# Joined HGRN2 products, decay rows spread by rounded products, and an earlier square in the down stage

**Profile.** One profiled execution on the slowest core, in us unless ns is written; L12 is line 12 of the kernel. 1 busy time (PEld: TensorE's weight loads), 2 busy tenths in 40 slices (PEclk: granted clock), 3 DMA queues, 4 the chain that ended last, 5 costly groups with the idle time before them and its releaser, 6 DMA issues.

```text
span 2381.3 us, 33028 instructions
## 1 busy us (share of the span) xinstructions
PE 2216.4 (93%) x12682; PEld 2105.6 (88%) x12682; DVE 1394.9 (59%) x2152; ACT 882.4 (37%) x1362; POOL 1175.8 (49%) x500
## 2 busy tenths in 40 slices
PE   4999989999989998999999999799999989999997
PEld 2899988889977898999989999697988879899997
DVE  4488666665564575785157777593747536554422
ACT  4432226411543526332262322543143434453222
POOL 4655555532343455655555544463323436565552
PEclk8999999999999999999999999899999999999999
DMA  7455654322322234554435566342222323333332
GB/s 275 142 195 201 221 205 133 115 71 76 96 92 83 89 107 150 195 194 153 130 131 202 198 203 240 125 133 88 71 89 81 106 67 111 124 124 124 126 122 70
DMA packets 95877, 324.93 MB, mean 136 GB/s; under 512 B 11136, under 2 KB 17536, under 8 KB 95232
## 3 DMA queue, kind: packets, MB, share of 16 engines
q1 hardware_dynamic: 88272, 313.06, 39.1%
q10 hardware_dynamic: 7472, 10.02, 1.2%
HBM read 318.84 MB, written 4.20 MB: 136 GB/s over the span
## 4 chain that ended last, share of the span: by engine, by line
issue 35%; PE 30%; POOL 28%; DVE 4%; ACT 2%; DMA 1%; POOLq 0%; DVEq 0%; SPq 0%; ACTq 0%
POOL wlo L652 28%; PE ps L685 7%; PE ps L687 7%; PE ps L686 7%; PE ps L887 2%; PE ps L835 1%; PE ps L836 1%; PE ps L837 1%; PE ps L971 1%; PE ps L1121 1%; PE ps L1123 0%; PE ps L1122 0%; PE ps L1098 0%; ACT whi L1197 0%; DMA pick<-in_pick 0%
## 5 line engine op out<-in xcount | busy, mean ns | idle before, releaser
L652 POOL TENSOR_TENSOR wlo<-raw,whi 128x1024 fp32r<-128x1024 f32 (+2 forms) x496 | 1175.6, 2381 | 1168.5 <-ACT whi L1197 1142.4
L1197 ACT CAST whi<-raw 128x1024 fp32r<-128x1024 f32 (+1 forms) x496 | 510.6, 1036 | 886.9 <-DMA raw<-in_w_f 420.7
L685 PE MATMUL ps<-h_hi,whi 128*128 128x384 f32 x2176 | 744.0, 342 | 11.4 <-DVE vb L1789 5.1
L687 PE MATMUL ps<-h_hi,wlo 128*128 128x384 f32 x2176 | 729.8, 335 | 0.0
L686 PE MATMUL ps<-h_lo,whi 128*128 128x384 f32 x2176 | 729.8, 335 | 0.0
L685 PEld LDWEIGHTS ps<-h_hi,whi 128*128 128x128 f32 x2176 | 410.5, 189 | 21.2 <-POOL wlo L652 8.1
L686 PEld LDWEIGHTS ps<-h_lo,whi 128*128 128x128 f32 x2176 | 410.8, 189 | 4.4 <-issue 1.0
L687 PEld LDWEIGHTS ps<-h_hi,wlo 128*128 128x128 f32 x2176 | 410.4, 189 | 0.0
L1768 DVE SCALAR_TENSOR_TENSOR mprod<-mrow,ps 128x1024 f32<-128x1024 f32 x208 | 253.3, 1218 | 7.4
L685 PE MATMUL ps<-act_hi,whi 128*128 128x384 f32 x704 | 240.0, 341 | 6.9 <-DVE vb L1789 3.5
L686 PE MATMUL ps<-act_lo,whi 128*128 128x384 f32 x704 | 238.7, 339 | 0.0
(11 more groups left out here) (295 smaller groups left out, 2742.4 us busy)
## 6 DMA issues: line engine op xcount, KB each, us to landing
raw<-in_w_f SPq DMA_DIRECT2D x192, 512.0 KB, 3.5
raw<-in_w_in SPq DMA_DIRECT2D x152, 512.0 KB, 3.5
mrow<-in_w_row SPq DMA_DIRECT2D x104, 512.0 KB, 4.4
raw<-in_w_down SPq DMA_DIRECT2D x64, 512.0 KB, 3.5
raw<-in_w_down SPq DMA_DIRECT2D x32, 384.0 KB, 3.2
raw<-in_w_branch SPq DMA_DIRECT2D x24, 512.0 KB, 3.4
raw<-in_w_mod SPq DMA_DIRECT2D x16, 512.0 KB, 6.5
raw<-in_w_out SPq DMA_DIRECT2D x16, 512.0 KB, 3.5
```

Source lines behind the costliest of these rows:

```text
L652: nc.gpsimd.tensor_tensor(wlo[s][:, 0:w], raw[s][:, 0:w], whi[s][:, 0:w].bitcast(F32), ALU.subtract).then_inc(w_split, 1)
L685: mm(out, hi_, xh[:, xc, :], start=start and n == 0, stop=False)
L687: last = mm(out, lo_, xh[:, xc, :], start=False, stop=stop and n == len(chunks) - 1)
L1197: act.copy(whi[s][:, 0:w], raw[s][:, 0:w]).then_inc(w_hi, 1)
```

**Timings so far.**

| what | value |
|---|---|
| time, median of three | 2397.89 us |
| the profiled execution's own time; its span | 2383.11 us; 2381.3 us |
| TensorE matmuls busy | 2216.4 us (93%) |
| TensorE weight loads busy (beside the matmuls) | 2105.6 us (88%) |
| VectorE busy | 1394.9 us (59%) |
| ScalarE busy | 882.4 us (37%) |
| GpSimd busy | 1175.8 us (49%) |
| HGRN2 of layer 0, 480 to 600 us: TensorE, VectorE, ScalarE busy | 117.47, 69.25, 22.90 us |
| two rounded products with 384 columns, start to start | 394.79 to 394.96 us, 0.17 us |
| VectorE `L1862` waiting for the square of `L1251`, all norms | 115.9 us |

**Reference program.**

```python
def _layer(x, mod, p, states):
    sh1, sc1, g1, sh2, sc2, g2, sh3, sc3, g3 = jnp.split(mod, N_MOD, axis=-1)
    x = _layernorm(ALPHA * x + 0.5 * g1 * _swiglu(_modulate(x, sh1, sc1), ...))
    y, new_states = _token_mixer(_modulate(x, sh2, sc2), p, states)
    x = _layernorm(ALPHA * x + g2 * y, ...)
    x = _layernorm(ALPHA * x + 0.5 * g3 * _swiglu(_modulate(x, sh3, sc3), ...))
    return x, new_states

def _hgrn2_scan(q, k, v, logf, state):      # run forward and backward, 4 heads of 128
    ...
    b = jnp.cumsum(logf, axis=2)
    e = b[:, :, :, None] - b[:, :, None, :]
    e = jnp.where(_causal(t)[:, :, None, None], e, -jnp.inf)
    att = jnp.einsum('bnthk,bnshk,bntshk->bntsh', q, k, jnp.exp(e))
    o = jnp.einsum('bntsh,bnshv->bnthv', att, v)
    ...

# mLSTM and SSD: a score matrix times a matrix of decays per head and direction
    dlog = jnp.where(_causal(t), bt[..., :, None] - bt[..., None, :] + it[..., None, :], -jnp.inf)
    seg = jnp.where(_causal(t), at[..., :, None] - at[..., None, :], -jnp.inf)
```

**Patch.** HGRN2: one group of twelve fp32 products per level serves both directions. ScalarE copies the keys of both into `y_hg`, each half block of tokens from its direction; the asks of both directions form one 128-column moving operand. VectorE's products by the decay take both directions in one operation, and its two predicated copies read banks 4 to 6, which are used at every level. The slots of the projections are redistributed.
Decay rows: VectorE splits `x_5` into a rounded part and a remainder, and two rounded products replace the fp32 one.
Down stage: the square of the block before is issued after the first of the three casts instead of after the third.
The array `keep` is made by two memsets in each layer instead of a load.

```diff
-SLOTS = {"hg": (10,) * 15 + (8,) * 3, ...
+SLOTS = {"hg": (10, 8) + (19,) * 7 + (8,) * 3, ...
...
+        WAY = NH * T
+        def crossed(a, first, *dims):
+            return bass.AP(tensor=a[:, 0, 0, 0:1].tensor, offset=a[:, 0, 0, 0:1].offset + first,
+                           ap=[list(a[:, 0, 0, 0:1].ap[0]), *(list(d) for d in dims)])
+        def asks_of(a, g, t, h):
+            return crossed(a, g * T + t * P + h, (WAY - h, 2), (2 * h, P // (2 * h)), (1, h))
+        def all_keys(a, h):
+            return crossed(a, 0, (WAY + h, 2), (2 * h, WAY // (2 * h)), (1, h))
+        def all_asks(a, h):
+            return crossed(a, h, (WAY - h, 2), (2 * h, WAY // (2 * h)), (1, h))
+        def before_asks(a, h):
+            return crossed(a, 0, (WAY + h, 2), (2 * h, WAY // (2 * h)), (0, h))
+        def behind_keys(a, h):
+            return crossed(a, h, (WAY - h, 2), (2 * h, WAY // (2 * h)), (0, h))
...
 # TensorE, hgrn
-                for j, (h, d) in enumerate(HG_LEVELS):
-                    pe.wait_ge(hg_u, max(j + 1, 2) + passed(hg_u))
-                    pe.wait_ge(hg_c, max(3, j + 2) + passed(hg_c))
+                fill(l, "hg", 1)
+                for j, h in enumerate(LEVELS):
+                    pe.wait_ge(hg_a, j + 1 + passed(hg_a))
+                    pe.wait_ge(hg_u, 2 + j + passed(hg_u))
+                    pe.wait_ge(hg_c, 3 + j + passed(hg_c))
                     for t in range(NT):
                         for g in range(NH):
-                            n = t * NH + g
-                            bank = (6, 4)[j % 2] + n // 8
-                            asks = qa[:, d, g, cols(t)].rearrange("p (b two h) -> p b two h", two=2, h=h)
-                            last = mm(ps[bank][:, n % 8 * 64:n % 8 * 64 + 64], kk[:, d, g, cols(t)],
-                                      asks[:, :, 1 - d, :], start=True, stop=True)
+                            last = mm(ps[4 + t][:, g * P:(g + 1) * P], y_hg[:, g, cols(t)], asks_of(qa, g, t, h),
+                                      start=True, stop=True)
                     last.then_inc(hg_m, 1)
-                    fill(l, "hg", 1 + j)
+                    fill(l, "hg", 2 + j)
...
 # TensorE, spread
-                mm(ps[bank][:, 0:T], ident[:, rr:rr + 1].to_broadcast([P, P]), x_5[:, :], start=True,
-                   stop=True).then_inc(pr_bc, 1)
+                row = picked[:, rr // 32, rr % 32:rr % 32 + 1].to_broadcast([P, P])
+                mm(ps[bank][:, 0:T], row, x5_hi[:, :], start=True, stop=False)
+                mm(ps[bank][:, 0:T], row, x5_lo[:, :], start=False, stop=True).then_inc(pr_bc, 1)
...
 # ScalarE, ffn (down stage)
                     for k in range(KTHIRDS):
                         ahead(l, first + k)
-                    if b:
-                        squared(2 * j, b - 1)
+                        if b and k == 0:
+                            squared(2 * j, b - 1)
...
 # ScalarE, hgrn
                 for slot in range(len(SLOTS["hg"])):
-                    fill_out(l, "hg", slot)
+                    j = slot - 1
+                    if slot:
+                        late_out(l, "hg", slot - 1)
+                    if 0 <= j < len(LEVELS):
+                        h = LEVELS[j]
+                        if j:
+                            act.wait_ge(hg_x, j + passed(hg_x))
+                        else:
+                            act.wait_ge(post, 8 + passed(post))
+                            act.wait_ge(hg_m, NT + passed(hg_m))
+                        act.copy(y_hg[:, :, :].rearrange("p g t -> p (g t)").rearrange(
+                            "p (b two h) -> p two b h", two=2, h=h), all_keys(kk, h)).then_inc(hg_a, 1)
+                    fill_out(l, "hg", slot, held=False)
...
 # VectorE, hgrn
-                for j, (h, d) in enumerate(HG_LEVELS):
+                for j, h in enumerate(LEVELS):
                     dve.wait_ge(hg_m, 3 + j + 1 + passed(hg_m))
-                    if d == 0:
-                        step.done()
...
-                    tt(qh[:, :, 1 - d, :], qh[:, :, 1 - d, :], whole(d), ALU.mult)
-                    tt(kh[:, :, d, :], kh[:, :, d, :], whole(1 - d), ALU.mult).then_inc(hg_u, 1)
...
+                    step.done()
+                    k_, f_ = all_keys(kk, h), behind_keys(fd, h)
+                    tt(k_, k_, f_, ALU.mult).then_inc(hg_x, 1)
+                    q_, f_ = all_asks(qa, h), before_asks(fd, h)
+                    tt(q_, q_, f_, ALU.mult).then_inc(hg_u, 1)
...
+                    got = banks8[:, 4:7, :].rearrange("p a b -> p (a b)").rearrange(
+                        "p (n d b h) -> p n d b h", d=2, n=NT * NH, h=h)
+                    for d in range(2):
+                        last = nc.vector.copy_predicated(
+                            dst[:, :, :, 1 - d, :], hmask[:, d, j:j + 1, :].to_broadcast([P, NT * NH, 64]).rearrange(
+                                "p n (b h) -> p n b h", h=h), got[:, :, d, :, :])
+                    last.then_inc(hg_c, 1)
...
 # VectorE, rows
+                s_(nc.vector.memset(keep[:, :, :].rearrange("p a b -> p (a b)"), 1.0))
+                s_(nc.vector.memset(keep[:, :, 0:1].rearrange("p a b -> p (a b)"), 0.0))
...
+                s_(cp(x5_hi[:, :], x_5[:, :]))
+                step(tt(x5_lo[:, :], x_5[:, :], x5_hi[:, :].bitcast(F32), ALU.subtract))
```

More of the change, by code:

```diff
@@ L136 @@
 SEQ = [sequence(l) for l in range(L)]
-SLOTS = {"hg": (10,) * 15 + (8,) * 3, "n0": (40, 40, 10, 6), "ml": (1,) * 8, "nm": (4, 1, 1), "si": (1,) * 6,
+SLOTS = {"hg": (10, 8) + (19,) * 7 + (8,) * 3, "n0": (40, 40, 10, 6), "ml": (1,) * 8, "nm": (4, 1, 1), "si": (1,) * 6,
          "sp": (1,) * 16, "n2": (6, 1, 1)}
@@ L166 @@
 TOTAL = {"br_a": 3, "br_hi": 8, "br_y": 3, "br_z": 12, "cv_t": 6, "act_done": 44,
-         "gate_t": 44, "gated": 44, "hg_c": 17, "hg_i": 1, "hg_k": 4, "hg_m": 17, "hg_p": 4, "hg_s": 4, "hg_t": 4,
-         "hg_u": 16, "ln_acc": 6, "ln_bc": 6, "ln_mean": 3, "ln_out": 24, "ln_rs": 3, "ln_s": 21, "ln_sq": 24, "ln_std": 3,
+         "gate_t": 44, "gated": 44, "hg_a": 7, "hg_c": 10, "hg_i": 1, "hg_k": 4, "hg_m": 10, "hg_p": 4, "hg_s": 4, "hg_t": 4,
+         "hg_u": 9, "hg_x": 7, "ln_acc": 6, "ln_bc": 6, "ln_mean": 3, "ln_out": 24, "ln_rs": 3, "ln_s": 21, "ln_sq": 24, "ln_std": 3,
          "ln_var": 3, "ln_x": 3,
@@ L175 @@
 LEVELS = (1, 2, 4, 8, 16, 32, 64)
-HG_LEVELS = tuple((h, d) for h in LEVELS for d in range(2))
 HG_STATES = ((0, 1), (1, 2), (0, 0), (1, 0))
-assert len(SLOTS["hg"]) == len(HG_LEVELS) + 4
+assert len(SLOTS["hg"]) == len(LEVELS) + 5
 def build(nc, ins, outs):
@@ L206, in build @@
         sgn = sb("sgn", [P, 1])
-        keep = sb("keep", [P, NT * C1])
+        picked = sb("picked", [P, 4, SH], F32R)
         pars = [sb(f"par{l}", [P, NPAR]) for l in range(L)]
@@ L249, in build @@
         (pos, hmask_in), _ = region(arena, ("pos", [P, KC, NL_TOK]), ("hmask_in", [P, 2, len(LEVELS), P // 2]))
-        (t_1, t_2, t_3, t_4, x_5, wb), g0 = region(
-            arena, *[(f"t_{i}", [P, NT, P]) for i in (1, 2, 3, 4)], ("x_5", [P, T]), ("wb", [P, P]))
+        (t_1, t_2, t_3, t_4, x5_hi, x5_lo, wb), g0 = region(
+            arena, *[(f"t_{i}", [P, NT, P]) for i in (1, 2, 3, 4)], ("x5_hi", [P, T], F32R), ("x5_lo", [P, T], F32R),
+            ("wb", [P, P]))
         (gates_a, y_hg, nyn0, nyn1, nsm), mix0 = region(
@@ L256, in build @@
         nyn = (nyn0, nyn1)
-        (ga, gb, r_w, r_e, r_u, r_n, cr, x_1, x_2, x_3, x_4, r_N, minit, coef, lastw, dlast), e1 = region(
+        keep, _ = at("keep", [P, NT, C1], g0 + (24 - GB) * T * 4 + NH * T * 4)
+        (ga, gb, r_w, r_e, r_u, r_n, cr, x_1, x_2, x_3, x_4, r_N, minit, coef, lastw, dlast, x_5), e1 = region(
             g0, *[(n, [P, T]) for n in ("ga", "gb", "r_w", "r_e", "r_u", "r_n")], ("cr", [P, NT, C1]),
             *[(n, [P, T]) for n in ("x_1", "x_2", "x_3", "x_4", "r_N")], ("minit", [P, NT]), ("coef", [P, 1]),
-            ("lastw", [P, 1]), ("dlast", [P, P]))
+            ("lastw", [P, 1]), ("dlast", [P, P]), ("x_5", [P, T]))
         (mq, mk, va, mo), e2 = region(
@@ L364, in build @@
         hg_u = signal("dve", "hg_u")
+        hg_x = signal("dve", "hg_x")
+        hg_a = signal("act", "hg_a")
         hg_m = signal("pe", "hg_m")
@@ L915, in inter @@
                     return last
-                pe.wait_ge(hg_u, 2 + len(HG_LEVELS) + passed(hg_u))
-                pe.wait_ge(hg_c, 3 + len(HG_LEVELS) + passed(hg_c))
+                pe.wait_ge(hg_u, 2 + len(LEVELS) + passed(hg_u))
+                pe.wait_ge(hg_c, 3 + len(LEVELS) + passed(hg_c))
                 clear("hg", 2, 3)
@@ L1160, in _ @@
             first_turn(U_MOD0 // 4 - 1)
-            pe.wait_ge(start_loads, 16 * (8 + L))
+            pe.wait_ge(start_loads, 16 * (7 + L))
             for l in range(L):
@@ L1207, in _ @@
             for dst, src in ((x, ins["x"]), (pos, ins["pos"]), (hmask_in, ins["hmask"]), (ident, ins["ident"]),
```

(36 more changed lines are left out.)

**Predicted.** The prediction took TensorE to bound the kernel where the change acts, busy 2216 of 2381 us. It summed 2397.9 - 21 (HGRN2) - 9 (decay rows) - 12 (down stage) = 2356 us, between 2334 and 2380.

**After the run.** Change in run time: -3.4%.

The changed kernel takes 2311.38 us (median of four, 2308.33 to 2315.92) against 2394.78 us (four runs of the kernel before, 2389.98 to 2403.89). The ratio is 0.966, interval 0.9633 to 0.9687: 83 us less. The forecast had the direction right and the size wrong: 2356 us, with 2334 as its lower bound.

The account below looks back on a forecast made before the run.

Parts of the forecast that it names:

- 21 for HGRN2: HGRN2 stage: joining both directions saves 37 us in all, less 8 us per layer of waits, so 21 us remain.
- 9 for the decay rows: Spreading of decay rows: two rounded products remove at most 24 us, counted as 9 because TensorE also waits in scan stages.
- 12 for the down stage: Down stage: the square ahead of the casts gives 12 us back; the row blocks on VectorE keep the rest.
- the 25.9 us that TensorE idles at the norms' last sums: Down stage: TensorE idles 25.9 us because VectorE waits for squares queued behind casts that wait for their weight transfer.
- saves 18.7 us per layer: HGRN2: columns are free, so seven groups fewer per layer, 2.67 us each, save 18.7 us per layer.
- 8 us per layer to waits: HGRN2: banks no longer alternate, so each level waits for VectorE's chain of the one before; 8 us per layer lost.
- The chain of VectorE: HGRN2: two key halves, two ask halves and two predicated copies, 8.4 us by means, against about 8 us of projections.
- up to 0.5 us per row: Decay rows: fp32 product 0.85 us, rounded products 0.17 us apart; at most 0.5 us saved on each of 48 rows.

**Why the prediction was wrong.**

The forecast was 2356 us, between 2334 and 2380: 2398 us less 21 for HGRN2, 9 for the decay rows and 12 for the down stage. The kernel took 2311.38 us, 83 us less than before.

**The main cause of the measured 83 us is the square.** Moved ahead of two weight casts in the down stage, it is worth 43.8 us: with it alone put back the kernel took 2355.13 us against 2311.38, and with it alone moved in the old kernel that one went from 2395.76 to 2352.60 us. HGRN2's joined products are worth 35.3 us (2346.67 us with the old HGRN2), the rounded decay rows 11.6 us (2323.02 us without them). The three add up to 90.7 us, 7 us more than the whole; the runs of each of these kernels spread over 3 to 12 us, so no overlap can be read out of that.

**The step that failed: the down stage, 12 us forecast, 43.8 us measured.** The forecast took the 25.9 us that TensorE idles at the norms' last sums as all there was to win, and held that VectorE's row blocks (its products of loaded rows, which stand between the sums in the first FFN) would keep half of it. It had no term for the clock. None of this held.
- The row blocks kept next to nothing: after the change 1.1 us of idling is left at the sums of layer 1, where there had been 13.6, and none in layer 0. What made the blocks long was a closed loop. The square waited on ScalarE behind the third cast, the cast for its weight transfer, the transfer in the DMA queue of SyncE behind row loads, the row loads for row buffers, the buffers for VectorE's row blocks, and those for the sum of the square before. TensorE needs 11.45 us for a block. In layer 1 one turn took 17.4 us, as VectorE waited 5.0 us for the first square, and the next two 12.8 us; in layer 0 three took 15.2, 12.7 and 12.6 us. The lag came due at the last sums.
- With the square early those turns take 11.4 to 11.5 us in layer 0, and 11.6, 9.3 and 9.3 us in layer 1. VectorE's own work is not always below TensorE's pace: two blocks of layer 1 with eight row operations still took it 14.2 and 11.9 us, which the shorter ones behind them made up. The stage lasts 89.8 us instead of 107.7.
- That it is the loop, and not the transfers alone, shows in the kernel with the square last and row blocks cut to 128 of 1024 columns: 26 of the 43.8 us came back with the same bytes moved. That the third cast is the one that counts shows in the kernel with the square behind the second: 2313.57 us, nothing lost.
- Lower clock added to the price, in one trace as much as the idling did. With the square alone put back, TensorE idled 22.4 us longer in the trace, and the same products kept it busy 22.0 us longer, at a mean granted clock of 0.967 instead of 0.978. In the kernel before, behind the 13.6 us of idling in layer 1, the granted clock was 0.50, half of 2.4 GHz, for the sums, and 0.84 for what follows them; together they took 15.7 us instead of 12.6. How much the clock adds differs between runs: the profiled execution of the kernel before, at 0.976, was only 29 us longer than the one with the square alone moved, 26.5 of them idle time. The Trainium skill ("TensorE: Matmul & The Clock Gate", section "What's actually happening") says that the throttled state is the default and that activity releases it; the granted 0.50 right behind the idle stretch agrees.

**HGRN2: mechanism right, loss mis-sized.** The forecast said that the columns are free, so that joining saves 18.7 us per layer, and gave back 8 us per layer to waits. The first holds: twelve fp32 products took 2.67 us with 64 columns and 2.63 us with 128. The trace shows two weight loads per fp32 product, one every 2.63 / 24, or 0.11 us. The Trainium skill ("TensorE: Matmul & The Clock Gate", section "LDWEIGHTS (loading the stationary operand)") puts a weight load at its columns over 1.2 ns, an estimate of 107 ns for 128 columns; the spacing in the trace agrees. That the loads set the pace, and so hid the moving columns, is a reading that no run tested.

The waits were smaller than forecast: 1.4 us before one level, 0.7 us (for a copy of ScalarE) at the projections after it, 2.3 us behind the last level, where one unit of projections stands between; the other six levels did not wait. The chain of VectorE was put at 8.4 us from the means of single-direction operations, which took anything from 0.94 to 3.2 us; with the joined ones, 1.75 us at nearly every level, and two predicated copies the chain was 5 to 7 us. The means were raised by products that ran beside GpSimd's operations. In layer 0 before the change, the 18 of these 28 products that ran while GpSimd rested took 0.94 to 0.96 us, and the 10 that overlapped one of its operations 1.5 to 3.2 us (timelines):

```profile
491.74 0.96 DVE L1981 TENSOR_TENSOR qa<-qa,fd 128x768 f32<-128x768 f32 x1 [2.58 <-PE ps L887]
505.28 8.53 POOL L652 TENSOR_TENSOR wlo<-raw,whi 128x1024 fp32r<-128x1024 f32 x3 [19.60 <-ACT whi L1197]
505.33 3.18 DVE L1981 TENSOR_TENSOR qa<-qa,fd 128x768 f32<-128x768 f32 x1 [3.17 <-PE ps L887]
```

So a joined product costs about two undisturbed single ones. Of the 14 joined ones in layer 0, 13 met no operation of GpSimd; the last one of the keys, which did, took 2.81 us instead of 1.76 and lengthened the wait behind the last level. Net, HGRN2 gave 15 us per layer in the trace, not 10.7.

**Decay rows: 9 us forecast, 11.6 us measured, but not for the stated reason.** The price was overrated: the forecast set up to 0.5 us per row, from 0.85 us of busy time per fp32 product, which the next product overlaps. From start to start such a product took 0.65 us (608.43 to 609.08 us in the kernel before), and a slot of the SSD stage with a projection in it fell from 5.48 to 5.20 us, so 0.28 us per row. In the two scan stages only 0.5 us per layer is left of that: with the rounded pair three stretches at a granted clock of 0.50 per layer (about 7, 3.4 and 3.4 us) appear there, and with the fp32 product, the rest unchanged, there were none (one in the old kernel with the square alone moved). The remaining gain lies outside these stages and its cause is open; the agreement with 9 us is luck.

**What else stays open.** The branch and output projections lost 5.9 us in the traces; a stretch at the lower clock in them is gone, but no run ties that to one part. The memsets that replace the load of `keep` were not run apart. The timed runs of the kernel before lay 7 to 21 us above its profiled one, so the traces explain 70 of the 83 us.

**What to carry to other kernels.**

When an engine waits at the end of a stage, look at the period of the stage, not at that wait: if loads, casts and sums recur at a longer interval than the bounding engine needs (12.6 to 17.4 against 11.45 us here), some loop through queues that work in order sets the pace, and breaking it at its cheapest link returns the lag of every turn. Where an engine works its operations off in the program's order, put a small one that others wait for ahead of one that itself waits for a transfer. Count idle time of TensorE with what the clock does behind it. And price a group of small products by start-to-start times at both widths before counting its columns as work; do not take busy time, or a mean over operations that other engines disturbed, for a price.

**What the runs showed of the hardware that was not expected.**

- A plain fp32 product of 128 x 128 weights takes the same time with 64 and with 128 moving columns (2.67 and 2.63 us for twelve, 0.22 us each). It does not hold at any width: with 384 columns one took 0.65 us.
- VectorE's products of two SBUF operands were slow exactly where they overlapped GpSimd: on 768 columns 0.94 to 0.96 us alone and 1.5 to 3.2 us beside it, on 1536 columns 1.75 us alone and 2.81 us beside it. The predicated copies did not show it (0.95 to 1.04 us either way from the third level on, after the change). No run changed GpSimd's work alone.
- The same change can shorten TensorE's products and lower its granted clock: with the rounded pair the scan stages of layer 0 went from 1.00 to 0.97, some 13.8 us of them at half clock. Why the clock fell there is not shown.
